# Moving one query projection of TensorE from the second to the third quarter of each unit

### Which function is being tuned?

```python
q = (xblk @ wq).reshape(PEER_BLOCK, PEER_HEADS, 2, D_HALF)
sc = jnp.einsum('thpc,hpnc->thpn', q, keys, preferred_element_type=jnp.float32)
s_top, i_top = lax.top_k(sc, PEER_TOPK)
...
best, pos = lax.top_k(cand, PEER_TOPK)
experts = jnp.take_along_axis(cand_idx, pos, axis=-1)
gates = jax.nn.softmax(best, axis=-1)
act = jax.nn.gelu(jnp.einsum('thkd,td->thk', u_tab[experts], xblk,
                             preferred_element_type=jnp.float32), approximate=False)
return jnp.einsum('thk,thkd->td', (gates * act).astype(v_tab.dtype), v_tab[experts])
```

### What does the change do?

The query of a unit is called in the third quarter (q = 2) instead of the second (q = 1). It then stands behind the second weighted sum and ahead of the third. All else stays.

```diff
--- before.py
+++ after.py
@@ -927,7 +927,7 @@
                         queries(AHEAD, HU * (n - FIRST + 2) + q)
                     if q == NV - 1 and FIRST <= n + 2 < UNITS:
                         scores(n + 2)
-                    if q == NV - 1 and n == FIRST - 1 or q == 1 and n >= FIRST and t < TT:
+                    if q == NV - 1 and n == FIRST - 1 or q == 2 and n >= FIRST and t < TT:
                         queries(t, h)
                     if q == NV - 1 and n % 2 == 1 and n + 1 < UNITS:
                         replicate((n + 1) // 2)
```

### What did one profiled run look like?

How to read it: one execution, slowest core, us unless ns; L and a number is a source line. 1 busy time by engine, 2 the same in 40 slices (tenths; PEclk the granted TensorE clock), 3 DMA queues, 4 the chain that set the end, 5 groups by cost and what they waited for, 6 DMA issues and landing times.

```text
span 3445.2 us, 31549 instructions
## 1 busy us (share of the span) xinstructions
PE 1932.6 (56%) x9976; PEld 914.9 (27%) x9976; DVE 2011.7 (58%) x5088; ACT 741.3 (22%) x2031; POOL 2067.3 (60%) x2211
## 2 busy tenths in 40 slices
PE   7996876666654873654444444444444444544433
PEld 3463543333222321321112222122122221222200
DVE  1437445567667774565565665566556655665563
ACT  1323211222233231122111211121111111121111
POOL 1325556666656565656666666666666666666664
PEclk9998988888766985866666666666666666666666
DMA  9738999999998999989999999999999999999997
GB/s 351 233 117 316 385 340 390 397 387 405 381 346 316 369 411 404 381 315 370 368 366 357 377 364 374 361 372 367 372 361 362 378 366 372 359 375 359 364 375 302
DMA packets 393188, 1228.50 MB, mean 357 GB/s; under 512 B 54563, under 2 KB 104719, under 8 KB 389678
## 3 DMA queue, kind: packets, MB, share of 16 engines
q0 software_dynamic: 305728, 1109.92, 84.1%
q1 hardware_dynamic: 69194, 84.56, 7.2%
q10 hardware_dynamic: 18100, 32.01, 2.7%
HBM read 1211.31 MB, written 16.04 MB: 356 GB/s over the span
## 4 chain that ended last, share of the span: by engine, by line
POOL 42%; issue 21%; PE 12%; DMA 10%; another core or an unknown queue 7%; DVE 6%; ACT 1%; DVEq 1%; SPq 0%; ACTq 0%; POOLq 0%
POOL arena L579 21%; POOL arena L564 21%; DMA arena<-in_peer_v,eid 5%; PE PS L889 4%; DMA arena<-in_peer_u,eid 4%; PE PS L766 3%; DVE arena L1629 3%; PE PS L709 1%; DMA arena<-in_w_ada 1%; PE PS L866 1%; PE PS L817 0%; PE PS L622 0%; PE PS L660 0%; POOL arena L588 0%
## 5 line engine op out<-in xcount | busy, mean ns | idle before, releaser
L1629 DVE CUSTOM_DVE_ANT_0 arena<-arena,PS 128x1024 f32<-128x1024 f32 x1056 | 1243.2, 1216 | 640.1 <-DMA arena<-in_peer_u,eid 497.0
L579 POOL DMA_INDIRECT arena<-in_peer_v,eid x1040 | 985.7, 948 | 799.3 <-remote 323.9
L889 PE MATMUL PS<-arena 128*32 128x512 f32 x4160 | 821.0, 885 | 959.7 <-DMA arena<-in_peer_v,eid 640.4
L564 POOL DMA_INDIRECT arena<-in_peer_u,eid x1056 | 1003.3, 950 | 399.0 <-issue 316.0
L889 PEld LDWEIGHTS PS<-arena 128*32 128x32 f32 x4160 | 164.2, 141 | 1456.8 <-issue 1422.4
L866 PE MATMUL PS<-arena 128*128 128x128 f32 x1280 | 199.7, 315 | 91.1 <-issue 89.3
L726 PE MATMUL PS<-arena 128*128 128x256 f32 (+1 forms) x576 | 193.5, 495 | 92.5 <-issue 61.1
L1237 ACT ACTIVATE arena<-sel,wgt 128x32 f32<-128x32 f32 x1056 | 230.9, 307 | 33.5 <-DVE wgt L1640 18.2
L1220 ACT ACTIVATE arena<-PS 128x256 f32<-128x256 f32 (+1 forms) x48 | 17.2, 358 | 966.1 <-remote 656.1
L866 PEld LDWEIGHTS PS<-arena 128*128 128x128 f32 x1280 | 183.5, 225 | 147.8 <-issue 145.3
L726 PEld LDWEIGHTS PS<-arena 128*128 128x128 f32 x576 | 122.0, 218 | 181.8 <-issue 110.6
(11 more groups left out here) (253 smaller groups left out, 2113.9 us busy)
## 6 DMA issues: line engine op xcount, KB each, us to landing
arena<-in_w_ada SPq DMA_DIRECT2D x24, 1024.0 KB, 10.8
arena<-in_peer_u,eid POOLq DMA_INDIRECT x1056
arena<-in_peer_v,eid POOLq DMA_INDIRECT x1056, 9.0
arena<-in_w_in SPq DMA_DIRECT2D x28, 512.0 KB, 10.0
arena<-in_peer_wq ACTq DMA_DIRECT2D x10, 1024.0 KB
arena<-in_peer_wq SPq DMA_DIRECT2D x4, 2048.0 KB, 48.3
arena<-in_x_prompt ACTq DMA_DIRECT2D x8, 512.0 KB, 4.9
arena<-in_w_in SPq DMA_DIRECT2D x16, 256.0 KB, 9.7
```

The costliest lines, as they stand in the source:

```text
L564: po.indirect_dma_start(out=Ur[:, k % RING, :], out_offset=None, in_=a["peer_u"], in_offset=bass.IndirectOffsetOnAxis(ap=eid[m % 4][:, k:k ...
L579: po.indirect_dma_start(out=Vrows[v_slot(m, k)], out_offset=None, in_=a["peer_v"], in_offset=bass.IndirectOffsetOnAxis(ap=eid[m % 4][:, k: ...
L889: last = mm(PS[j * GT:(j + 1) * GT, half, :], dsel[m % 2][:, k, :], Vrows[v_slot(m, k)][:, half * 512:(half + 1) * 512], start=m % 2 == 0 ...
L1629: last = ve.tensor_tensor_reduce(out=Ur[:, k % RING, :], in0=Ur[:, k % RING, :], in1=hP, scale=1.0, scalar=0.0, op0=ALU.mult, op1=ALU.add, ...
```

### How long did it take before?

| | |
|---|---|
| median of 3 runs | 3454.39 us (3452.52 to 3457.35) |
| profiled execution | 3447.21 us, span 3445.2 us |
| busy: POOL (GpSimd), DVE (VectorE), PE (TensorE), ACT (ScalarE) | 60%, 58%, 56%, 22% of the span |
| chain that ended last, by engine | POOL 42%, issue 21%, PE 12%, DMA 10% |
| one gather on GpSimd | 0.94 us, and 0.30 us of issue to the next |
| data moved, mean | 357 GB/s over the span |

### Faster or slower?

The edit cost 0.51% of the run time.

The changed kernel takes 3463.03 us (median of 19 runs, 3451.86 to 3482.9), the kernel before 3449.72 us (median of 19, 3434.95 to 3463.84): the ratio of the means is 1.0051, 95% interval 1.0033 to 1.0069, so about 18 us slower; the medians lie 13.3 us apart. The profiled execution took 3461.18 us, its span is 3459.2 us.

What follows compares the result with a forecast made beforehand. GpSimd's stream of gathers was taken as the bound, 39.7 us of a unit's about 46 us; 19 odd units x 3 us = 57 us, more than half swallowed, left about 20 us more: 3474 us, range 3430 to 3512 us.

Steps and rivals of the forecast that it cites:

- Slower, and by how much: Whole kernel: about 20 us more, 3474 us; chances 0.50 slower, 0.23 within 0.2%, 0.27 faster.
- The failed step: TensorE, odd units 25 to 61: third sum starts some 3 us later, 19 x 3 = 57 us, more than half swallowed.
- The wait of 2.09 us: GpSimd's second wait for a free row in an odd unit: released by the third sum, ending 3 us later.
- The 203.6 us: GpSimd's waiting for a row of the weighted sums to come free, given as 203.6 us in all.
- That an even unit is free: Even units: moving the query looks free, as the third sum waits 7.53 us for its rows anyway.
- The side remark: Scores behind the third sum come later, and with them the gelu for which VectorE already waits 103.8 us; no price.
- The strongest other way: Odd units: TensorE loses nothing, 4.83 us wait gone in half of 19, 46 us gained, 3408 us; chance of faster 0.27.

### Why was the prediction right, and where its reasons were not?

**The cause of the outcome.** The moved query makes the scores, which TensorE does later in the same unit, reach ScalarE about 11 us later; ScalarE copies them ahead of its gelu, and VectorE, which needs the gelu for its weights, waited 426.1 us for it from 1500 to 3420 us instead of 103.8 us. That used up the lead with which VectorE had waited for its gathered `u` rows (335.0 us before, 27.4 us after). In three places the scores came later still (67.6 to 68.0 us after the unit's first gather, where 57.1 us is the median); there nothing of the lead was left and GpSimd had to hold its gathers: 19.7 us instead of 1.2 us, against a loss of about 18 us (1.0051, 1.0033 to 1.0069). With the query moved and ScalarE's copies put behind the gelu, the kernel took 0.9989 of before; with the query at its old place and the same order of ScalarE, 0.999. That the lead absorbed the rest of the new waiting is read from the sums of waits; no run changed the lead alone. The place of the query costs nothing once the gelu does not stand behind the scores.

**Slower, and by how much: right.** The forecast was 3474 us, some 20 us more than the 3454.39 us of the first 3 runs of the kernel before; measured were 3463.03 us, and about 18 us more by the ratio. But the sum that led there was of another path.

**The failed step: the third sum comes 3 us later and costs GpSimd 3 us in each of 19 odd units, 57 us, of which more than half is swallowed.** It failed at three points.

- What holds the third sum. The forecast put the query, at 11 us, between the second and the third sum. In the odd unit 45 the moved query took 4.48 us, and the third sum then waited 2.77 us for its rows. It came 1.8 us later, counted from the gather of `u` rows that follows (2471.41 and 2477.14 us, before 2473.32 and 2480.88 us).
- Which sum releases the gather. The wait of 2.09 us was said to end with the third sum. By the kernel's ring of 10 slots, the third and fourth gather of a quarter wait for the sum of two quarters earlier; this one stands in the fourth quarter and so waits for the second sum, which the move brings earlier. With the change that wait was gone. The gather that the third sum releases stands in the next unit. In the kernel before it started at 2488.33 us without a wait, 13 us after the sum's recorded end; in the changed kernel it waited 3.52 us.
- What it costs. GpSimd's waits for the `v` ring were 13.79 us in two units before and 13.82 us after, 285.1 and 277.2 us from 1500 to 3420 us, and a unit took 46.2 us in both. The waits only moved from one sum to another. With ScalarE's copies put behind the gelu, the third sum of the odd units began even 9 us later, and the kernel lost nothing.

That my total came near is luck of two sizes: one third of 57 us happens to be what the other path lost. The 203.6 us given for all of GpSimd's waiting also left out 68.2 us that the same list of waits puts down to the sums by name.

**That an even unit is free: wrong.** The third sum was right to be called free: it still waited 3.70 us for its rows. But the scores behind it came 10.9 us later in an even unit too, and held the gelu there as well.

**The side remark was the cause.** That the scores come later, and the gelu with them, was said in one sentence with the right row (103.8 us) and no price. It should have been followed: which engine has the copy of the scores ahead of something that another one waits for, and how much lead has that one? The 335 us of VectorE waiting for `u` rows were on the same view, and they are the likely reason why 322 us more of waiting cost only about 18 us.

**The strongest other way, the wait of 4.83 us gone for good in half of the odd units, 46 us gained: wrong for the same reason.** That wait fell to 3.29 us and the one of 2.09 us went, but gathers that had not waited before now stood for 3.48 and 3.52 us.

**What stays open.** TensorE's records put the last matmul of the scores at 2523.86 us in the even unit, and ScalarE's copy follows only at 2533.91 us. The 10.9 us are therefore not matmul time there, and the runs do not show what holds the scores back in between. In the odd unit the matmuls of the scores are themselves recorded late, from 2481.01 to 2488.44 us, with pauses of up to 1.72 us between them that the trace puts down to issue. Nor do the runs show why the query took some 15 us in two units where GpSimd then waited.

### What carries over to other kernels?

When work is moved inside one engine's program, look at every consumer of what stands behind it, and at what that consumer has queued after it: an in-order engine that waits for something not yet needed (the scores of two units ahead) delays something that is (the gelu of this unit). Waiting time of an engine on its data is lead, and a new wait is paid from it first: 322 us of new waiting cost about 18 us here, and a run in which small copies ahead of each gelu made VectorE wait 786 us for it was slower by 4.3%. To see whether a place in one program matters by itself, take away the coupling in the other one and run both places.

### What did the runs show of the hardware that was not expected?

TensorE's scores became visible to ScalarE long after their recorded matmuls, and in step with the end of a pause of GpSimd. In the changed kernel the scores of the even unit are recorded like this (timeline of TensorE):

```profile
2517.41 3.26 PE L889 MATMUL PS<-arena 128*32 128x512 f32 x16 [3.70 <-DMA arena<-in_peer_v,eid]
2520.48 0.65 PE L877 MATMUL PS<-arena 128*32 128x128 f32 x13
...
2523.86 0.39 PE L877 MATMUL PS<-arena 128*32 128x128 f32 x1 [1.17 <-issue]
```

ScalarE, idle for 9.69 us, starts its copy at 2533.91 us, and GpSimd's gather, which had stood for 3.41 us for the sum ahead of the scores, starts at 2533.99 us. The same pair is at 2487.41 us (ScalarE's copy of a query whose matmuls are recorded from 2464.16 us, 4.48 us long) and 2487.81 us (GpSimd, after 3.52 us). With ScalarE's copies behind the gelu it is there too, at 2523.76 and 2523.84 us, after a pause of 3.57 us. In the kernel before, the scores followed such a pause: GpSimd went on at 2524.57 us and ScalarE copied at 2526.73 us. It is no accident of one unit: from 1600 to 3300 us all 37 copies of the scores in the kernel before start 2.1 to 2.9 us after such a pause, while in the changed kernel all 19 for which ScalarE waited over 2 us start within 0.5 us of a pause's end, 17 of them 0.07 or 0.08 us ahead of it. Not every wait for TensorE keeps this step: at 2422.03 us in the kernel before, ScalarE copied a query whose matmuls are recorded to 2411.44 us, and no pause of GpSimd ends within 10 us of it. So what the move changed may be on which side of the pause the scores fall; that GpSimd's pause lets the results through, and not the other way round, was not tried.

The Trainium skill, Perfetto Trace Analysis, section "Tensor Engine Instruction (MATMUL, LD_WEIGHTS)", says that the end of a TensorE instruction in a profile is worked out and not observed, and that the passing on of its semaphore lies outside the recorded span. The trace agrees as far as it goes: about 9.7 us lie between the last recorded end of the scores (2523.86 + 0.39 us) and their use.

The small copies on ScalarE were not the even filler that I took them for: 16 of them ran in 1.63 us, and then gaps of up to 6.93 us stood between the others, which the trace puts down to issue. The same 32 matmuls of the query, too, took a different time by place: in the odd units from 29 to 61 the median is 12.1 us before, 4.9 us in the changed kernel and 15.4 us with ScalarE's copies also put behind the gelu. In unit 45 before, 5.2 of its 11.1 us are gaps that the trace puts down to issue.
